# The chain from the router to the first expert round, rebuilt for two token tiles at once

**Trace summary.** How to read it: one execution, slowest core, us unless ns; L and a number is a source line. 1 busy time by engine, 2 the same in 40 slices (tenths; PEclk the granted TensorE clock), 3 DMA queues, 4 the chain that set the end, 5 groups by cost and what they waited for, 6 DMA issues and landing times.

```text
span 2172.2 us, 29066 instructions
## 1 busy us (share of the span) xinstructions
PE 1961.5 (90%) x11356; PEld 1520.9 (70%) x11356; DVE 1207.3 (56%) x2115; ACT 903.4 (42%) x1552; POOL 148.6 (7%) x200
## 2 busy tenths in 40 slices
PE   7989877778889779999999999999989898999999
PEld 7859733223567555457888788888877655999999
DVE  4657752211386554764344676666664366566665
ACT  5454321111455244664323343323246556445553
POOL 0000022235100000000000000000000000000000
PEclk8979889988999878999999999999999999999999
DMA  8616469998436430002333444455543100554654
GB/s 295 204 55 232 139 249 400 401 399 314 155 123 227 131 99 1 20 20 78 97 97 97 136 136 149 141 187 192 191 147 123 40 20 26 188 176 137 190 179 136
DMA packets 217929, 343.64 MB, mean 158 GB/s; under 512 B 20546, under 2 KB 165442, under 8 KB 216898
## 3 DMA queue, kind: packets, MB, share of 16 engines
q1 hardware_dynamic: 189426, 285.37, 38.5%
q0 software_dynamic: 28224, 55.64, 7.9%
q10 hardware_dynamic: 144, 0.79, 0.1%
HBM read 390.99 MB, written 1.05 MB: 180 GB/s over the span
## 4 chain that ended last, share of the span: by engine, by line
PE 75%; DMA 9%; DVE 8%; ACT 4%; issue 3%; POOL 0%; DVEq 0%; ACTq 0%; SPq 0%; POOLq 0%
PE PS L771 19%; PE PS L772 18%; PE PS L773 18%; DMA SCR<-in_w_exp 6%; PE PS L877 3%; PE PS L1055 2%; PE PS L893 2%; DVE JUNK L1910 2%; PE PS L905 2%; ACT CR L1263 1%; DVE CR L1624 1%; PE PS L883 1%; PE PS L1193 1%; DMA SCR<-in_w_exp,IDS 1%; DMA LC<-in_w_mod 1%
## 5 line engine op out<-in xcount | busy, mean ns | idle before, releaser
L1624 DVE TENSOR_TENSOR CR<-ring,CR 128x1024 fp32r<-128x1024 f32 x328 | 399.5, 1222 | 380.4 <-ACT CR L1263 365.7
L771 PE MATMUL PS<-HH,CR 128*128 128x256 f32 (+1 forms) x1488 | 504.2, 339 | 50.3 <-DVE CR L1624 29.3
L772 PE MATMUL PS<-HL,CR 128*128 128x256 f32 (+1 forms) x1488 | 493.8, 332 | 0.0
L773 PE MATMUL PS<-HH,CR 128*128 128x256 f32 (+1 forms) x1488 | 493.4, 332 | 0.0
L1263 ACT ACTIVATE CR<-ring 128x1024 fp32r<-128x1024 f32 x328 | 343.7, 1050 | 291.1 <-PE PS L773 288.3
L771 PEld LDWEIGHTS PS<-HH,CR 128*128 128x128 f32 x1488 | 288.5, 194 | 86.3 <-issue 60.4
L771 PE MATMUL PS<-AR,CR 128*128 128x256 f32 (+1 forms) x960 | 319.4, 333 | 10.0 <-DVE AR L1733 10.0
L772 PE MATMUL PS<-AR,CR 128*128 128x256 f32 (+1 forms) x960 | 318.3, 332 | 0.0
L773 PE MATMUL PS<-AR,CR 128*128 128x256 f32 (+1 forms) x960 | 318.1, 331 | 0.0
L772 PEld LDWEIGHTS PS<-HL,CR 128*128 128x128 f32 x1488 | 288.7, 194 | 29.2 <-issue 4.3
L773 PEld LDWEIGHTS PS<-HH,CR 128*128 128x128 f32 x1488 | 288.1, 194 | 25.3
(11 more groups left out here) (250 smaller groups left out, 2551.9 us busy)
## 6 DMA issues: line engine op xcount, KB each, us to landing
ring<-in_w_in SPq DMA_DIRECT2D x66, 1024.0 KB, 5.4
ring<-in_ffn_w SPq DMA_DIRECT2D x64, 1024.0 KB, 5.4
LC<-in_w_mod POOLq DMA_DIRECT2D x48, 512.0 KB, 3.7
ring<-in_w_exp SPq DMA_DIRECT2D x16, 1536.0 KB
SCR<-in_w_exp SPq DMA_DIRECT2D x16, 1536.0 KB
BR<-in_w_mod POOLq DMA_DIRECT2D x48, 512.0 KB, 3.7
ring<-in_w_out SPq DMA_DIRECT2D x12, 1024.0 KB, 5.0
HHF<-in_w_exp SPq DMA_DIRECT2D x8, 1536.0 KB
```

Of the source, the lines that this page charges most:

```text
L771: pe.matmul(bank, wh, xh, start=start, stop=False)
L772: pe.matmul(bank, wh, xl, start=False, stop=False)
L773: return pe.matmul(bank, wl, xh, start=False, stop=stop)
L1624: dve.tensor_tensor(lo, src, hi, ALU.subtract).then_inc(lo_done, 1)
```

**Starting point.**

| what | value |
|---|---|
| time, median of 3 runs | 2170.05 us (2166.59 to 2173.87) |
| profiled execution, its own time | 2173.99 us |
| its span in the trace | 2172.2 us |
| TensorE busy | 1961.5 us, 90% of the span |
| VectorE busy | 1207.3 us, 56% |
| ScalarE busy | 903.4 us, 42% |
| mean HBM read and write | 180 GB/s |
| mean granted TensorE clock | 0.949 of full speed |

**Reference program.**

```python
def hierarchical_moe(h, w_rg, b_rg, w_re, b_re, w_gate, w_up, w_down):
    g_prob = jax.nn.softmax(hf @ w_rg + b_rg); g_sel = jnp.argmax(g_prob, axis=-1)
    g_w = take(g_prob, g_sel)
    e_in_group = take((hf @ w_re + b_re).reshape(-1, 4, 8), g_sel)
    top_p, top_i = lax.top_k(jax.nn.softmax(e_in_group), 2)
    top_p = top_p / jnp.sum(top_p, axis=-1, keepdims=True)
    combine = sum(one_hot(g_sel * 8 + top_i, 32) * (g_w * top_p)[..., None])
    for each expert e:
        hid = silu(h @ w_gate[e]) * (h @ w_up[e])        # 256 wide
        y = y + (hid * combine[:, e]) @ w_down[e]
    return y
```

**Change tried.**

- The router's logits of both token tiles are made in one pass over the features, with the bias first, and VectorE picks groups and experts for both tiles in each operation instead of one tile after the other.
- The normed tokens are turned as their high and low parts (16 + 16 transposes, each bank copied by ScalarE) instead of as whole values that ScalarE and VectorE split afterwards. The last two chunks of the first round therefore wait for these transposes before they land in `HHF` and `HLF`.
- The accumulators are cleared right behind the ranks, ahead of the gather.
- The diagonal matrices on VectorE go; the token rows are made by eight matmuls with a broadcast column against the identity, behind the first round's gate and up. The first round's scatter matrix and lane weights come behind them.
- The overflow numbers are computed in the middle of the places instead of at the end.
- Gate and up waits for the gathered features of its chunk only (two of four at first).

```diff
                     sp.wait_ge(tile_ready, after_router)
+                    if n >= 4:
+                        sp.wait_ge(h_turned, 2 * ST * (n - 3))
...
-            tm3_small("router", ST, 36, SM[0:1, 256:256 + 36])
-
+            W = split_weights()
+            logits = [open_tile(f"router{j}")[:, 0:36] for j in range(ST)]
             for j in range(ST):
-                for d in range(KD):
-                    mm = pe.transpose(PS[:, 4 + 2 * j + d // 4, (d % 4) * P:(d % 4) * P + P],
-                                      NS2[:, d, j * P:j * P + P], IDENT)
-                    if d % 4 == 3:
-                        mm.then_inc(h_turned, 1)
+                pe.matmul(logits[j], ONES[0:1, :], SM[0:1, 256:256 + 36], start=True, stop=False)
+            for k in range(KD):
+                pe.wait_ge(normed, waits.pop(0))
+                for j in range(ST):
+                    at = slice(j * P, j * P + P)
+                    mm = product(logits[j], (HH[:, k, at], HL[:, k, at]), [w[:, k, :] for w in W], k, False, k == KD - 1)
+                    if k == KD - 1:
+                        mm.then_inc(tile_ready, 1)
+
+            for i in range(4 * ST):
+                if i >= 2 * ST:
+                    pe.wait_ge(h_copied, i - 2 * ST + 1)
+                j, half = i // 2 % ST, i % 2
+                for d in range(4 * half, 4 * half + 4):
+                    at = d * 2 * S + j * P
+                    mm = pe.transpose(PS[:, 4 + i % 4, (d % 4) * P:(d % 4) * P + P],
+                                      (HHF if i < 2 * ST else HLF)[:, at:at + P], IDENT)
+                mm.then_inc(h_turned, 1)
...
-            pe.wait_ge(diag_ready, 1)
-            for v in range(2):
-                pe.matmul(PS[:, 1 + v, :], ONES, JUNK[:, v * 512:v * 512 + 512], start=True, stop=True
-                          ).then_inc(rows_ready, 1)
-
-            pe.wait_ge(h_lo, 4)
+            pe.wait_ge(h_copied, 4 * ST)
...
-                elif dp == 2:
-                    pe.wait_ge(rows_copied, 2)
+                if g == 1 and dp == 0:
+                    pe.wait_ge(rows_copied, 1)
...
-                pe.wait_ge(slots_copied, 4 * (b // 2) + 4)
                 if b:
                     pe.wait_ge(hid_copied, b)
                 for q in range(4):
+                    pe.wait_ge(slots_copied, 4 * (b // 2) + max(q + 1, 2))
...
+            def token_rows():
+
+                for v in range(2):
+                    for i in range(4):
+                        mm = pe.matmul(PS[:, 1 + v, i * P:i * P + P],
+                                       VALS[:, 2 * v + i // 2, i % 2:i % 2 + 1].broadcast_to([P, P]), IDENT,
+                                       start=True, stop=True)
+                    mm.then_inc(rows_ready, 1)
...
+                    if b == 0:
+                        pe.wait_ge(rows_copied, 2)
...
                 if b:
                     scatter(b - 1)
+                else:
+                    token_rows()
...
-            for j in range(ST):
-                r = TMP[:, 1, j * S:j * S + S]
-                act.wait_ge(router_group, j + 1)
-                act.activation(r[:, 44:48], r[:, 40:44], ACT.Exp, accum_out=r[:, 48:49]).then_inc(router_exp, 1)
-                act.wait_ge(router_top, j + 1)
-                act.activation(r[:, 107:108], r[:, 106:107], ACT.Exp).then_inc(router_exp, 1)
-                if j == 0:
-                    for i in range(2 * ST):
-                        act.wait_ge(h_turned, i + 1)
-                        act.activation(HTH[:, i // 2, (i % 2) * 512:(i % 2) * 512 + 512], PS[:, 4 + i, :], ACT.Copy
-                                       ).then_inc(h_hi, 1)
-
-            for v in range(2):
+            def turned(i):
+                act.wait_ge(h_turned, i + 1)
+                act.activation((HTH if i < 2 * ST else HTL)[:, i // 2 % ST, (i % 2) * 512:(i % 2) * 512 + 512],
+                               PS[:, 4 + i % 4, :], ACT.Copy).then_inc(h_copied, 1)
+            turned(0)
+            turned(1)
+            act.wait_ge(router_group, 1)
+            act.activation(RX["gexp"], RX["gsub"], ACT.Exp).then_inc(router_exp, 1)
+            for i in range(2, 4 * ST):
+                turned(i)
+            act.wait_ge(router_top, 1)
+            act.activation(RX["ratio"], RX["dist"], ACT.Exp).then_inc(router_exp, 1)
+
+            def copy_rows(v):
...
                 act.activation(HID[:, b % 2, :], GU[:, 0:S], ACT.Silu).then_inc(silu_done, 1)
+                if b == 0:
+                    for v in range(2):
+                        copy_rows(v)
...
+            def route():
...
+                lg = RX["logits"].rearrange("p (t n) -> p t n", t=ST)
+                for j in range(ST):
+                    ins = dve.tensor_copy(lg[:, j, :], bank(f"router{j}")[:, 0:36])
+                    ins.then_inc(freed["dve"], 1)
+                own(f"router{ST - 1}")
...
+                def first_of_max(out, v, m, n):
                     step(dve.tensor_reduce(m, v, AX.X, ALU.max))
-                    step(dve.scalar_tensor_tensor(out=tmp, in0=v, scalar=m, in1=pri, op0=ALU.is_equal, op1=ALU.mult))
-                    step(dve.tensor_reduce(col["best"], tmp, AX.X, ALU.max))
-                    step(dve.tensor_scalar(out, tmp, col["best"], None, ALU.is_equal))
-                first_of_max(r[:, 52:56], r[:, 0:4], col["gmax"], pri4, r[:, 56:60])
-                dve.tensor_scalar(r[:, 40:44], r[:, 0:4], col["gmax"], None, ALU.subtract).then_inc(router_group, 1)
-                e8 = r[:, 64:72]
-                step(dve.tensor_scalar(e8, r[:, 4:12], r[:, 52:53], None, ALU.mult))
-                for g in range(1, N_GROUPS):
-                    step(dve.scalar_tensor_tensor(out=e8, in0=r[:, 4 + 8 * g:12 + 8 * g], scalar=r[:, 52 + g:53 + g],
-                                                  in1=e8, op0=ALU.mult, op1=ALU.add))
-                oh1, oh2 = r[:, 80:88], r[:, 88:96]
-                first_of_max(oh1, e8, col["m1"], pri8, r[:, 72:80])
-                step(dve.scalar_tensor_tensor(out=r[:, 96:104], in0=oh1, scalar=NEG, in1=e8, op0=ALU.mult, op1=ALU.add))
-                first_of_max(oh2, r[:, 96:104], col["m2"], pri8, r[:, 72:80])
-                dve.tensor_tensor(col["dist"], col["m2"], col["m1"], ALU.subtract).then_inc(router_top, 1)
-                group = r[:, 52:56].rearrange("p (g o) -> p g o", o=1).broadcast_to([P, N_GROUPS, PER_GROUP])
-                for i, oh in enumerate((oh1, oh2)):
-                    one = oh.rearrange("p (o e) -> p o e", o=1).broadcast_to([P, N_GROUPS, PER_GROUP])
-                    step(dve.tensor_tensor(PICK[:, i, j, :].rearrange("p (g e) -> p g e", g=N_GROUPS), one, group,
-                                           ALU.mult))
-                ins = dve.tensor_tensor(BOTH[:, j, :], PICK[:, 0, j, :], PICK[:, 1, j, :], ALU.add)
-                if j < ST - 1:
-                    step(ins)
-                else:
-                    ins.then_inc(masks_ready, 1)
-
-            def route_weights(j):
-                r, col = columns(j)
-                dve.wait_ge(router_exp, 2 * j + 2)
-                step(dve.reciprocal(col["gw"], r[:, 48:49]))
-                step(dve.tensor_scalar(col["s"], col["ratio"], 1.0, None, ALU.add))
-                step(dve.reciprocal(col["s"], col["s"]))
-                step(dve.tensor_tensor(VALS[:, 2, j:j + 1], col["s"], col["gw"], ALU.mult))
-                step(dve.tensor_tensor(VALS[:, 3, j:j + 1], VALS[:, 2, j:j + 1], col["ratio"], ALU.mult))
+                    step(dve.tensor_tensor(tiles("equal", n), v, per_tile(m, n), ALU.is_equal))
+                    step(dve.tensor_tensor(tiles("equal", n), tiles("equal", n), priority(n), ALU.mult))
+                    step(dve.tensor_reduce(RX["best"], tiles("equal", n), AX.X, ALU.max))
+                    step(dve.tensor_tensor(out, tiles("equal", n), per_tile(RX["best"], n), ALU.is_equal))
+                group, e8 = tiles("group", N_GROUPS), tiles("e8", PER_GROUP)
+                first_of_max(group, lg[:, :, 0:N_GROUPS], RX["gmax"], N_GROUPS)
+                dve.tensor_tensor(tiles("gsub", N_GROUPS), lg[:, :, 0:N_GROUPS], per_tile(RX["gmax"], N_GROUPS),
+                                  ALU.subtract).then_inc(router_group, 1)
+                of_group = group.rearrange("p t (g o) -> p t g o", o=1).broadcast_to([P, ST, N_GROUPS, PER_GROUP])
+                in_group = RX["in_group"].rearrange("p (t g e) -> p t g e", t=ST, g=N_GROUPS)
+                step(dve.tensor_tensor(in_group, lg[:, :, N_GROUPS:36].rearrange("p t (g e) -> p t g e", g=N_GROUPS),
+                                       of_group, ALU.mult))
+                step(dve.tensor_reduce(e8, in_group.rearrange("p t g e -> p t e g"), AX.X, ALU.add))
+                first, second = tiles("first", PER_GROUP), tiles("second", PER_GROUP)
+                first_of_max(first, e8, RX["m1"], PER_GROUP)
```

(106 more changed lines are left out.)

**After the run.** The kernel needs nearly the same time, 0.36% less.

The changed kernel takes 2160.06 us (median of 20 runs, 2155.99 to 2170.83) against 2167.81 us before (20 runs, 2159.09 to 2177.95). The ratio is 0.9964 with a 95% interval of 0.9952 to 0.9976, that is 5 to 10 us less. In a second session it was 2161.69 against 2166.66 us, ratio 0.9972 (0.9957 to 0.9988). The profiled execution took 2162.84 us by its own time; its span is 2161.0 us.

A forecast was written before the change was run, and what follows sets the result against it. The expert stage was taken as bound by its weight stream, released by the first gate and up; about 12 us gained on the chain, less losses to clock and token rows, net about 10: 2160 us, between 2152 and 2168.

The forecast's parts named there:

- The main cause: Expert stage: an earlier start of the first gate and up (303.86 us before) moves the whole weight stream about as much.
- One reading in the forecast: Router chain, just before the expert stage's first round: DMA engines stand nearly idle at 40 GB/s.
- The sum of the chain: Router through gather: savings of 3.5, 8.2, 2.5 and 0.5 less costs of 1.6 and 1.3, about 12 us gained.
- The router with both tiles in step: TensorE's end of the router: about 275.8 us before, 272.3 with both tiles in step, a gain of 3.5 us.
- Row products and clearing off the path: Ahead of the gather: row products (3.78 us) and clearing (4.42 us) leave the path, 8.2 us gained.
- Picks for both tiles in one operation: VectorE's routing: both tiles at once cost about 1.3 us more than tile 1 alone.
- Subtractions and weights: VectorE's chain: subtractions of the turned parts go, 2.48 us less, and the weights save about 0.5 us.
- Overflow numbers: VectorE's path: they move onto it with two operations of 0.69 us and a small one, about 1.6 us more.
- The lower clock: Gathers behind a waiting TensorE: some run at the lower clock, about 1.5 us given back.
- The slower end of the forecast: Lower clock through gather and first gate and up (3 and 7 us more), late rows drying the stream: about 2178 us.
- The token rows: Between first gate and up and hidden turn: about 4 us in round 0, mostly hidden by four chunks in flight.
- All behind the stream moves as much: Expert stage and after: an earlier first gate and up moves the stream and all behind it by about as much.

The follow-up runs named there:

- the reordering alone: Kernel before with accumulators cleared behind the ranks, broadcast-column token rows behind first gate and up, no diagonal products, overflow numbers behind first gather matrix: 2162.65 us, ratio 0.9977.

**Why the prediction was right in time, and where its steps missed.**

The time forecast, 2160 us, was met: the changed kernel took 2160.06 us, ratio 0.9964 (0.9952 to 0.9976) to the kernel before. That it was met so closely is luck: the forecast took 10 us off 2170.05 us, the median of three runs; over 20 runs the kernel before took 2167.81 us and the gain was 7.8 us, and the two misses cancel.

**The main cause** is the earlier start of the first gate and up, which releases the expert weight stream. Counted from the first scaled piece of the norm ahead of the router, it starts 9.7 us sooner (32.15 us against 41.84), the first reload of a weight slot goes out 10.3 us sooner, and the full rounds, with the DMA engines at a share of 1.03 and 401 GB/s in both kernels, keep a lead of about 8 us (8.5 in the first pair of traces, 7.9 in the second). With VectorE delayed by about 10 us just ahead of the first gather matrix, and all other parts of the change in place, the start was back at 42.04 us and the time at 1.0006 (0.9991 to 1.0022) of the kernel before: the whole gain hangs on that moment. One reading in the forecast was too wide: the DMA engines do not stand idle through the router chain. In the kernel before they carry the first six chunks at a share of 1.02 from 284 to 292 us and stand still from about 293 us to the first reload at 306.43. The argument needs only that last stretch.

**The sum of the chain.** The forecast counted 12 us up to the gather; 11.0 were measured.
- The router with both tiles in step: 3.5 us forecast, 3.44 measured at the copy of tile 1's logits.
- Row products and clearing off the path: 8.2 us forecast. From the end of the places to the first gather matmul it was 9.17 us before and 2.12 after, a gain of 7.0. The two took 7.42 us of path before, not the sum of their busy times, since their ends overlap, and the gather matrix took 0.4 us longer to get to TensorE than the diagonals had.
- Picks for both tiles in one operation: 1.3 us more forecast, 0.1 us less measured (5.08 before, 4.97 after, from the copy of tile 1's logits to the masks). An operation over 16 elements takes 0.17 to 0.18 us, no more than one over 8 had taken (0.16 to 0.23), and the sum over the groups is one product and one reduction in place of a chain of four.
- Subtractions and weights: 3.0 us less forecast, 1.8 measured, since VectorE now waits 1.10 us for ScalarE's exponentials, queued behind eight copies, and stands still for another 0.29 us ahead of the places.
- Overflow numbers: 1.6 us more forecast. They took 1.6 us, and the places as a whole grew by 1.4, since two products of the places became one.

**The lower clock.** About 1.5 us forecast for the gathers, 1.3 measured in the start of the gate and up (lead 11.0 at the first gather, 9.7 at the gate and up). TensorE had waited 5.38 us; its gathers then took 6.45 us, at a granted clock of 0.50 from 282 to 284 us and 0.58 from 284 to 286. Where the token rows filled part of that wait, the rows ran at the lower clock and the gathers took 4.54 us, most of them at 1.00. The Trainium skill, "TensorE: Matmul & The Clock Gate", in Part 1 ("What's actually happening"), says that "the default state is throttled, and activity releases the throttle"; by that rule the matmuls right behind an idle TensorE are the ones that pay, and both traces agree. The slower end of the forecast (the lower clock through all of gather and gate and up) did not come: the gate and up ran at 1.00 in every trace.

**The token rows.** The forecast counted their leaving the path as gain and set against it 4 us in round 0, mostly hidden. The 4 us were right (the turn came 12.55 us behind the start of the gate and up, 8.64 before), and so was "mostly hidden": the DMA engines ran dry for about 1.5 us. The gain was not there. With the same eight row matmuls put back ahead of the first gather, they ran in TensorE's wait for VectorE, the gate and up started 1.0 us sooner still (31.16 us), the stream ran without the gap, and the kernel took 2155.45 us beside 2161.69 for the changed one; the intervals of the two overlap, and in the full rounds the trace shows 2.8 us. The place behind the gate and up pays nothing; what is left of the change here is the early clearing, and row products that need no diagonal matrices and so fit into TensorE's wait.

**All behind the stream moves as much.** The forecast carried the whole shift of the start through to the end and put no loss behind the full rounds. This step missed by a term of 2 to 5 us. The lead of about 8 us in the full rounds was 3.2 us in one pair of traces and 6.4 in the other when the accumulators were added to X, behind the last round. From the loads of the eighth round, the last full one, to that addition it took 112.5 and 112.8 us in the kernel before and 117.8 and 114.3 in the changed one. The start is not what costs this: the changed kernel with the start put back by 9.9 us took 114.7. Between kernels that differ in the start alone the shift was kept, within the spread of the traces: the addition moved by 6.9 and 10.3 us. TensorE waits longer for the second overflow expert that each of the last four rounds fetches by an indirect load (22.1 and 19.7 us in all, 17.7 and 18.1 before); which part of the new order makes these waits longer stays open. Two traces of each kernel do not fix the sum: from the addition to the end, where nothing was changed, they also differ (1605.3 and 1605.5 us before, 1604.8 and 1601.6 changed). The timing says 7.8 us where 10 were forecast, with 5 to 10 in its interval.

**What was not seen beforehand.** The early overflow numbers look like a condition of the gain, and not only a cost. With the reordering alone on the kernel before, the first gate and up started 7.6 us sooner, but its last quarter waited 2.43 us for overflow weights and the full rounds kept just 2.7 us of lead; that kernel took 0.9977 (0.9963 to 0.9992) of the time before. The load had been asked for at about the moment when the second round's chunks went out. The Trainium skill, "DMA: Bandwidth & Descriptors", section "Issuing engines are not separate DMA queues", states that transfers started by different engines run on the same 16 DMA engines and interleave; this trace fits that, with 6.2 us from the issue of that small load to the matmul it released. No run moved the overflow numbers alone, so this stays an argument from one trace. Nor does the timing show what the router for two tiles adds: in one session the reordering alone took 2162.65 us and the whole change 2161.69. And the profiled pair did not measure the change: 7.5 of its 11.2 us lie ahead of the router, most of it in a stretch where one execution ran at a granted clock of 0.50 and the other at 1.00.

**What to carry to other kernels.**

Where a stage is bound by a weight stream that reuses its slots, look for the instruction that frees the first slot; what shortens the chain to it is worth nearly its full length as long as the stream stays full, and work put right behind it can leave the stream dry a few us later. Before work is moved off a path, ask whether the engine waits there anyway: TensorE's wait for VectorE could hold the token rows for nothing, and the gathers behind them then ran mostly at the upper clock. And before the spans of two traces are compared, line them up at the last event that the change can't touch.

**What the runs showed of the hardware.**

- Eight row matmuls in front changed the rate of the 32 gathers behind them: 6.45 us after a wait of 5.38 us, 4.54 us after 3.28 us of matmuls. Behind a wait of 2.89 us, with the reordering alone, the gathers took 4.09 us at a granted clock of 1.00.
- These small VectorE operations cost by count, not by width: doubling 8 elements to 16 left them at 0.16 to 0.18 us.
- A whole stretch of 10 us at a granted clock of 0.50 near the start of the program came in some executions and not in others, with TensorE busy throughout in both; the first scaled piece of the norm, behind it, stood at 262.02 us in one trace of the kernel before and at 257.01 in the other, nearly as far apart as the change moved the time.
